# Seven-product gate, sixteen weight slots and a reordered expert stage in one hybrid encoder layer

### What is the reference?

```python
D_MODEL, SEQ, N_EXPERTS, TOP_K, D_FF_EXPERT, PLE_DIM = 2048, 256, 32, 2, 512, 256   # float32 throughout
...
h = h + jnp.concatenate([attn_out, conv_out], axis=-1) @ w_o[i]
hn = rms_norm(h, g_ffn[i])
h = h + hierarchical_moe(hn, w_group[i], b_group[i], w_expert[i], b_expert[i], w1[i], w3[i], w2[i])
gate = jax.nn.sigmoid(rms_norm(h, g_ple[i]) @ w_ple_gate[i])
h = h + gate * (p[i] @ w_ple_proj[i])
...
# in hierarchical_moe: combine is (tokens, experts), zero but for the two experts chosen
for e in range(N_EXPERTS):
    hid = jax.nn.silu(t @ w1[e]) * (t @ w3[e])
    out = out + combine[:, e:e + 1] * (hid @ w2[e])
```

### Which lines change?

The weight ring has 16 slots; 14 are its own and the last two lie in the part of the activation buffer `xT` that the gathered tokens do not use. The expert loop has two pairs in its body. In a pair, the transposes of the SiLU products stand between the second and the third part of the next gather, and all four scatters of a pair, save the last pair's, follow the last w2 block. The wait for `xg` ahead of the w2 products stays where it was. The count of tokens is read before the last pair, and one branch holds the last pair with all further passes, another the last pair alone. The gate computes every 2x2 arrangement of 128x128 by 128x512 blocks in seven products in place of eight (the Strassen-Winograd form): VectorE forms four combinations of the activations per step of a half (kept for both halves) and four of the weights per step, and merges the seven sums at the end of each half. Its weight ring has eight slots. The transfers of the attention bias are issued by ScalarE in place of GpSimd.

```diff
-RING = 12
+RING = 16
+RING_OWN = 14
+GATE_RING = 8
...
-        ring = sb("ring", [P, RING, ROW])
+        ring = sb("ring", [P, RING_OWN, ROW])
         h = sb("h", [P, T, D])
         xn = sb("xn", [P, T, D])
-        xT = sb("xT", [P, KT, S])
-        att = sb("att", [P, 3, HEADS, S])
+        xa = sb("xa", [P, (KT + 3 * HEADS) * S])
...
+        gate_t = [xn[:, 0, :].rearrange("p (j n) -> p j n", j=4), xn[:, 1, :].rearrange("p (j n) -> p j n", j=4),
+                  ring[:, 8, :].rearrange("p (j n) -> p j n", j=4)]
+        gate_s = ring[:, 10:12, :].rearrange("p a n -> p (a n)").rearrange("p (j b s) -> p j b s", j=4, b=8)
+        gate_u = ring[:, 12:14, :].rearrange("p h (j n) -> p h j n", j=4)
+        gate_o = [y.rearrange("p (j n) -> p j n", j=4), work[:, 0:2048].rearrange("p (j n) -> p j n", j=4)]
...
+        ENDS = (1, 6, 2, 7, 5, 3, 4)
+        gate_bank = [{p: j for j, p in enumerate(ENDS)}, {p: (7, 0, 1, 2, 3, 4, 5)[j] for j, p in enumerate(ENDS)}]
+        BLOCKS = ((0, 0), (1, 1), (0, 1), (1, 0))
+        def gate_step_used(eng, n):
+            if n % 8 < 6:
+                eng.wait_ge(s_gate, 6 * (n // 8) + n % 8 + 1)
+            else:
+                eng.wait_ge(s_gate_p, 7 * (n // 8) + 7)
+        def ended(half, p):
+            return 7 * half + ENDS.index(p) + 1
...
+        def slots(slot, n):
+            if slot < RING_OWN:
+                return ring[:, slot:slot + n, :].rearrange("p u f -> p (u f)")
+            at = (KT // 2) * S + (slot - RING_OWN) * ROW
+            return xa[:, at:at + n * ROW]
...
+            def load_moe(ii, j, arrived):
+                slot = j % RING
+                pair = 2 * ii + j // PAIR_UNITS % 2 if isinstance(ii, int) else ii * 2 + j // PAIR_UNITS % 2
+                sp.dma_start(slots(slot, TWO), moe_source(pair, j % PAIR_UNITS)).then_inc(arrived[slot], 16)
+            def load_turn(s, arrived, used, ii, js):
+                for j in js:
+                    sp.wait_ge(s["unit"], CREDIT + TURN * (used + ii) + (j - RING + TWO))
+                    if j < TURN:
+                        load_moe(ii, j, arrived)
+                    else:
+                        load_moe(ii + 1, j - TURN, arrived)
+            def load_turns(s, arrived, used):
+                with nc.sync.Fori(0, TURNS - 1) as ii:
+                    load_turn(s, arrived, used, ii, range(RING, TURN + RING, TWO))
+                load_turn(s, arrived, used, TURNS - 1, range(RING, TURN - RING, TWO))
+            def load_end(s, arrived, used):
+                load_turn(s, arrived, used, TURNS - 1, range(TURN - RING, TURN, TWO))
...
+                elif u < RING_OWN:
+                    sp.wait_ge(s_dense, DENSE_END)
                 else:
-                    sp.wait_ge(s_dense, DENSE_END)
+                    sp.wait_ge(s_log, 1)
+                    sp.wait_ge(s_ple, 8)
                 load_moe(0, u, moe_in)
...
+            with nc.sync.If(count > SLOTS):
+                load_end(main, moe_in, 0)
...
+            with nc.sync.If(count < SLOTS + 1):
+                load_end(main, moe_in, 0)
             for n in range(KT):
-                slot = n % RING
-                if n < RING:
+                slot = n % GATE_RING
+                if n < GATE_RING:
                     sp.wait_ge(main["unit"], CREDIT + PAIR_UNITS * PAIRS - RING + n + 1)
                 else:
-                    sp.wait_ge(s_gate, n - RING + 1)
-                if n == 0:
-                    with nc.sync.Fori(1, PASSES) as turn:
-                        with nc.sync.If(count > SLOTS * turn):
-                            sp.wait_ge(over["unit"], CREDIT + PAIR_UNITS * PAIRS * turn)
-                            sp.sem_inc(s_passes, 1)
+                    gate_step_used(sp, n - GATE_RING)
...
+            act.wait_ge(s_lag, 1)
+            act.dma_start(bias_dram.rearrange("q g n -> g q n"), lag_bias[:].unsqueeze(1).to_broadcast([HEADS, P, LAGS]))\
+               .then_inc(s_lag_dram, 16)
...
-            for b in range(0, 8, 2):
+            with nc.scalar.If(count > SLOTS):
+                experts(main, PAIRS - 1)
+                with nc.scalar.Fori(1, PASSES) as turn:
+                    with nc.scalar.If(count > SLOTS * turn):
+                        with nc.scalar.Fori(0, PAIRS) as i:
+                            experts(over, PAIRS * (turn - 1) + i)
+                        act.wait_ge(over["add"], CREDIT + 8 * PAIRS * turn)
+                        act.sem_inc(s_passes, 1)
+            with nc.scalar.If(count < SLOTS + 1):
+                experts(main, PAIRS - 1)
+            act.wait_ge(main["add"], CREDIT + 8 * PAIRS)
+            for b in range(8):
                 xT_evac(2, R_PLE, b)
-            act.wait_ge(main["add"], CREDIT + 8 * PAIRS)
-            for t in range(T):
-                act.wait_ge(s_sq, T + 4 + t)
-                nc.scalar.activation(work[:, 0:2048], h[:, t, :], ACT.Square, accum_out=ss[:, 2 + t:3 + t]).then_inc(s_sq, 1)
-            row_norm(2)
+                if b in (1, 2):
+                    t = b - 1
+                    act.wait_ge(s_sq, T + 4 + t)
+                    nc.scalar.activation(work[:, 0:2048], h[:, t, :], ACT.Square, accum_out=ss[:, 2 + t:3 + t]).then_inc(s_sq, 1)
+                if b == 2:
+                    row_norm(2)
...
+                act.wait_ge(s_gate_p, ended(half, 1))
+                nc.scalar.activation(gate_u[:, half, 0, :], ps[:, gate_bank[half][1], :], ACT.Copy).then_inc(s_gate_p1, 1)
+                for j, (t, c) in enumerate(BLOCKS):
+                    act.wait_ge(s_gate_c, 4 * half + j + 1)
+                    g = gate_o[half][:, 2 * t + c, :]
+                    nc.scalar.activation(g, g, ACT.Sigmoid, scale=ss[:, 6 + t:7 + t]).then_inc(s_gate_act, 1)
...
+            def gate_right(n):
+                dve.wait_ge(gate_in[n % GATE_RING], 16 * (n // GATE_RING + 1))
+                if n >= 3:
+                    gate_step_used(dve, n - 3)
+                unit = ring[:, n % GATE_RING, :]
+                rows, t = unit.rearrange("p (k n) -> p k n", k=2), gate_t[n % 3]
+                link(nc.vector.tensor_tensor(t[:, 0:2, :], rows[:, :, 512:1024], unit[:, 0:1024].rearrange("p (k n) -> p k n", k=2),
+                                             ALU.subtract))
+                link(nc.vector.tensor_tensor(t[:, 2, :], rows[:, 1, 512:1024], t[:, 0, :], ALU.subtract))
+                nc.vector.tensor_tensor(t[:, 3, :], t[:, 2, :], rows[:, 1, 0:512], ALU.subtract).then_inc(s_gate_t, 1)
+            def gate_left(b):
+                dve.wait_ge(s_xT_act, 16 + 2 * b + 2)
+                a11, a12 = xT[:, 2 * b, 0:P], xT[:, 2 * b + 1, 0:P]
+                a21, a22 = xT[:, 2 * b, P:S], xT[:, 2 * b + 1, P:S]
+                link(nc.vector.tensor_tensor(gate_s[:, 0, b, :], a21, a22, ALU.add))
+                link(nc.vector.tensor_tensor(gate_s[:, 1, b, :], gate_s[:, 0, b, :], a11, ALU.subtract))
+                nc.vector.tensor_tensor(gate_s[:, 2, b, :], a11, a21, ALU.subtract).then_inc(s_gate_s, 1)
+                nc.vector.tensor_tensor(gate_s[:, 3, b, :], a12, gate_s[:, 1, b, :], ALU.subtract).then_inc(s_gate_s, 1)
+            def gate_merge(half):
+                u, o, bank = gate_u[:, half], gate_o[half], gate_bank[half]
+                dve.wait_ge(s_gate_p1, half + 1)
+                dve.wait_ge(s_gate_p, ended(half, 6))
+                link(nc.vector.tensor_tensor(u[:, 1, :], ps[:, bank[6], :], u[:, 0, :], ALU.add))
+                dve.wait_ge(s_gate_p, ended(half, 2))
+                nc.vector.tensor_tensor(o[:, 0, :], ps[:, bank[2], :], u[:, 0, :], ALU.add).then_inc(s_gate_c, 1)
+                dve.wait_ge(s_gate_p, ended(half, 7))
+                link(nc.vector.tensor_tensor(u[:, 2, :], ps[:, bank[7], :], u[:, 1, :], ALU.add))
+                dve.wait_ge(s_gate_p, ended(half, 5))
+                link(nc.vector.tensor_tensor(u[:, 3, :], ps[:, bank[5], :], u[:, 1, :], ALU.add))
+                nc.vector.tensor_tensor(o[:, 3, :], ps[:, bank[5], :], u[:, 2, :], ALU.add).then_inc(s_gate_c, 1)
+                if half:
+                    final(half, 0)
+                dve.wait_ge(s_gate_p, ended(half, 3))
+                nc.vector.tensor_tensor(o[:, 1, :], ps[:, bank[3], :], u[:, 3, :], ALU.add).then_inc(s_gate_c, 1)
+                if half:
+                    final(half, 1)
+                dve.wait_ge(s_gate_p, ended(half, 4))
+                nc.vector.tensor_tensor(o[:, 2, :], u[:, 2, :], ps[:, bank[4], :], ALU.subtract).then_inc(s_gate_c, 1)
+            def final(half, j):
+                t, c = BLOCKS[j]
                 c0 = half * 1024 + c * 512
-                dve.wait_ge(s_gate_act, b + 1)
-                g = xn[:, t, c0:c0 + 512]
+                dve.wait_ge(s_gate_act, 4 * half + j + 1)
+                g = gate_o[half][:, 2 * t + c, :]
                 link(nc.vector.tensor_tensor(g, g, ple[:, t, c0:c0 + 512], ALU.mult))
```

(208 more changed lines are left out.)

83 lines of the change are left out of this document (22 added, 61 removed).

### What did one profiled run look like?

One profiled execution on the slowest core, in us unless ns is written; L12 is line 12 of the kernel. 1 busy time (PEld: TensorE's weight loads), 2 busy tenths in 40 slices (PEclk: granted clock), 3 DMA queues, 4 the chain that ended last, 5 costly groups with the idle time before them and its releaser, 6 DMA issues.

```text
span 1570.1 us, 20085 instructions
## 1 busy us (share of the span) xinstructions
PE 1532.2 (98%) x8498; PEld 898.7 (57%) x8498; DVE 304.0 (19%) x582; ACT 192.0 (12%) x355; POOL 16.1 (1%) x29
## 2 busy tenths in 40 slices
PE   7999999999999999999999999999999999998998
PEld 3344588886444755645645645645655655653443
DVE  1006244105403111111111111111112112011011
ACT  1101111100003010110110111011011011011200
POOL 0001100000000000000000000000000000000000
PEclk9999999999999999999999999999999999999999
DMA  9723633554435799999999999999999999999500
GB/s 323 297 83 121 194 121 121 197 168 178 138 130 215 296 429 429 428 428 429 428 430 429 428 428 429 428 430 429 428 427 429 428 430 429 428 426 423 225 27 27
DMA packets 45408, 498.84 MB, mean 318 GB/s; under 512 B 5448, under 2 KB 5608, under 8 KB 14144
## 3 DMA queue, kind: packets, MB, share of 16 engines
q1 hardware_dynamic: 43488, 492.85, 76.7%
q0 software_dynamic: 976, 2.63, 0.9%
q10 hardware_dynamic: 912, 2.90, 0.5%
HBM read 494.68 MB, written 3.67 MB: 317 GB/s over the span
## 4 chain that ended last, share of the span: by engine, by line
PE 93%; DMA 4%; issue 1%; DVE 1%; ACT 0%; SPq 0%; ACTq 0%
PE ps L1260 27%; PE ps L1281 14%; PE ps L1107 11%; PE ps L1094 8%; PE ps L1242 8%; PE ps L1224 7%; PE ps L1147 7%; PE ps L1321 7%; DMA ring<-in_w_in 3%; DMA ring<-in_moe 1%; PE ps L1017 1%; PE ps L970 1%; ACT work L576 0%; PE ps L1033 0%; PE ps L1209 0%
## 5 line engine op out<-in xcount | busy, mean ns | idle before, releaser
L1260 PE MATMUL ps<-ring,xT 128*64 128x256 f32 x4096 | 445.6, 380 | 0.0
L1260 PEld LDWEIGHTS ps<-ring,xT 128*64 128x64 f32 x4096 | 292.8, 137 | 148.2 <-issue 2.7
L1281 PE MATMUL ps<-ring,work 128*64 128x512 f32 x1024 | 230.6, 597 | 13.7 <-ACT work L576 12.9
L1094 PE MATMUL ps<-ring,xT 128*128 128x512 f32 x384 | 169.5, 602 | 4.4 <-DMA ring<-in_w_in 3.3
L1107 PE MATMUL ps<-xT,ring 128*128 128x256 f32 x768 | 171.7, 380 | 0.0
L1281 PEld LDWEIGHTS ps<-ring,work 128*64 128x64 f32 x1024 | 76.1, 137 | 153.9 <-issue 136.0
L1107 PEld LDWEIGHTS ps<-xT,ring 128*128 128x128 f32 x768 | 143.4, 191 | 18.3
L916 DVE TENSOR_TENSOR h<-ps,h 128x512 f32<-128x512 f32 x128 | 88.5, 692 | 280.7 <-PE ps L1242 280.7
L1094 PEld LDWEIGHTS ps<-ring,xT 128*128 128x128 f32 x384 | 73.7, 194 | 96.4 <-issue 92.2
L1242 PE MATMUL ps<-bias,work 128*128 128x512 f32 x256 | 122.7, 612 | 0.0
L1224 PEld LDWEIGHTS ps<-work,xn 128*128 128x128 f32 x1024 | 115.6, 192 | 6.3 <-issue 6.3
(11 more groups left out here) (174 smaller groups left out, 500.8 us busy)
## 6 DMA issues: line engine op xcount, KB each, us to landing
ring<-in_moe SPq DMA_DIRECT2D x192, 2048.0 KB, 16.2
ring<-in_w_in SPq DMA_DIRECT2D x32, 768.0 KB, 4.3
ring<-in_w_in SPq DMA_DIRECT2D x16, 1024.0 KB, 28.8
ring<-in_wo SPq DMA_DIRECT2D x16, 1024.0 KB, 4.8
ring<-in_gate SPq DMA_DIRECT2D x16, 1024.0 KB, 22.9
ring<-in_w_in SPq DMA_DIRECT2D x16, 512.0 KB, 3.8
xT<-in_xT SPq DMA_DIRECT2D x4, 512.0 KB, 9.3
h<-in_x SPq DMA_DIRECT2D x2, 1024.0 KB, 44.5
```

What stands on the lines that cost most here:

```text
L1094: m = nc.tensor.matmul(ps[:, b, :], xT[:, k, t * P:(t + 1) * P], w[:, n * 512:(n + 1) * 512], start=(k == 0), stop=(k == KT - 1))
L1260: m = nc.tensor.matmul(ps[SLOTS * half:SLOTS * (half + 1), 2 + 2 * e + w, 0:SUB], xg[:, k, SLOTS * e:SLOTS * (e + 1)], rows[:, kk, SUB * h ...
L1281: m = nc.tensor.matmul(ps[SLOTS * e:SLOTS * (e + 1), 4 + c, :], hidT[:, e, k % 2, SLOTS * (k // 2):SLOTS * (k // 2 + 1)], rows[e][:, k, :] ...
```

### How fast was the old version?

| | us |
|---|---|
| median of 3 runs | 1570.2 (1570.09 to 1570.98) |
| the profiled execution, its own time | 1571.87 |
| its span in the trace | 1570.1 |
| TensorE busy | 1532.2 (98%) |
| VectorE busy | 304.0 (19%) |
| ScalarE busy | 192.0 (12%) |
| mean DMA throughput | 318 GB/s |
| gate matmuls (L1321), busy | 110.7 |

### What happened to the run time?

Slower: a run takes 0.93% more time than it did.

The changed kernel takes 1587.1 us (median of 4 runs, 1584.32 to 1588.62), the kernel before, beside it, 1570.6 us: a ratio of 1.0093, 95% interval [1.0079, 1.0107]. It is 0.9% slower, and the forecast was 0.9% faster. The profiled execution took 1584.32 us, with a span of 1582.5 us against 1570.1 us before, so the two traces show 12.4 us of the difference.

A forecast was written before the change was run, and what follows sets the result against it. The prediction took TensorE, busy 98% of the span, as the bound where the change acts. Its terms, -1.5 -13.8 -7.0 +2.5 +3.1 +3.0, summed to -13.7 us, giving 1556.5 us, range 1550 to 1562.

The forecast's parts named there:

- strongest way to a slower kernel: First half of the gate: VectorE's combinations take twice the estimate and set the pace, about 1576 us; slower given 0.04.
- branch ahead of the last pair: Expert loop: the branch now stands before the last pair and gives back 2.5 us.
- expert pairs and slots: Expert stage: moved transposes and four more slots together 2.4 us less, of which 1.5 us was kept.
- gate stage, last add to end: Gate: product saving 13.8 us and earlier start 7.0 us, against a 3.1 us bubble and 3.0 us more tail; -14.7 us.
- The wait ahead of the w2 products only changes its releaser: Each expert pair: ScalarE's copy leaves the path, the wait for xg on VectorE's 0.69 us evacuation stays; 0.1 us a pair.
- Four more slots: Expert weight ring: they remove at most the 0.8 us wait in the last pair.
- the case that the wait ahead of the w2 products vanished: Expert pairs: the 0.85 us waits go, TensorE gains 13 us until full DMA engines hold it; about 1547 us.
- The gate: Gate stage: seven products for eight and an earlier start save 13.8 and 7.0 us; bubble and tail cost 3.1 and 3.0.
- The products' busy time: Gate products on TensorE: the seventh-product form saves an eighth of 110.7 us, 13.8 us.
- From the last add of the experts to the first product: Before the gate: of 9.4 us, 6.1 behind branches, an add and a copy remain; 7.0 us less.
- TensorE's wait for VectorE's combinations in the first step: Gate's first step: two weight combinations and an activation combination come before product 5, a bubble of 3.1 us.
- From the last product's modelled end to the end of the span: Kernel's end: merges and finals of the last blocks queue on VectorE, each 0.69 us; 3.0 us more tail.

### Why was the prediction wrong?

The prediction said 1556.5 us, 14 us faster. Measured were 1587.1 us, 16.5 us slower. **The main cause is the length of TensorE's loop body.** With two pairs in it, every jump back to its start stops TensorE for about 4 us and drops its clock. In the changed kernel six jumps back cost 28.6 - 4.9 = 23.7 us of standing still, and the w1 and w3 products behind them took 28.88 to 30.36 us in place of 27.78, 10.8 us in all: 34.5 us. The kernel before with nothing but a two-pair body on TensorE grew from 1572.2 to 1614.3 us; the changed kernel with TensorE's pairs written out took 1554.5 us, and with one pair in the body 1558.0 us.

The step that failed is a term left at nothing: the sum has no cost for doubling TensorE's loop body, and that cost measured 34.5 us, more than the 31.9 us that the pairs, the gate and the earlier start gained together. The prediction read the diff for waits, products and buffers. It did price a branch, from the 6.1 us behind the old branches, and took 2.5 us for the one ahead of the last pair; that one measured 6.7 us. It did not ask what a jump costs when its target must be brought in. Its strongest way to a slower kernel was a VectorE too slow for its new combinations of weights and activations; VectorE kept up, and in the gate it stood waiting for TensorE between its weight combinations, 0.55 us and more at a time.

What the runs show of the mechanism: a body of one pair holds 406 matmul records and as many weight loads, 812 in all, and is jumped back over without a stop and with 0.39 MB of instructions moved in the whole run; two pairs, 1624 records beside waits and register instructions, bring 1.39 MB and a stop at each jump. The second pair of the same body begins without one, though its waits are computed from the same registers, and so does the pair behind the loop's last turn. With the pairs written out 1.13 MB came in and none of the six stops was there. The instruction queue dates it: it brought nothing during 816 us of one-pair turns, nine packets of 16 KB in every turn of two pairs that a jump back began, six or seven for two pairs written out, and exactly one packet inside each stop. So it is neither the volume nor the register arithmetic but the jump back to code that is no longer held. What the two or three packets more per turn hold is not shown; code behind the end of the body, brought in vain ahead of the jump, is a guess. The length at which the stops begin lies between the two bodies and was not measured.

The Trainium skill, in "Runtime: NRT & Kernel Launch", section "Instruction fetch mechanics", says that TensorE's instruction memory holds 128 KiB, 2048 instructions, filled in blocks of 256 by sequential prefetch, and that a taken branch whose target is not in the held window waits for a fetch. The stops at the long body, each with one packet of 16 KB in it, and the straight run without them agree. The 1624 records alone are fewer than 2048, and the waits and register instructions beside them were not counted, so no run here tests the figure of 2048. The same section speaks of a window of two pages; the one-pair body, 812 instructions at the least, is longer than two blocks of 256 and was jumped back over without a stop, so for TensorE the measurement decides for a larger one.

The terms, in spans of the two traces:

| step | forecast | measured | how |
|---|---|---|---|
| jumps back over the long body | 0 | +34.5 | 23.7 stopped, 10.8 slow |
| branch ahead of the last pair | +2.5 | +6.7 | 4.9 stopped, then 29.60 for 27.78 |
| transposes that head a pair, at the low clock | 0 | +3.0 | 0.44 to 0.69 for 0.22, seven times |
| expert pairs and slots | -1.5 | -10.7 | 15 pairs of 57.67 for 58.32, the last 1.1 shorter, 0.8 of it a wait for weights |
| gate stage, last add to end | -14.7 | -15.3 | 111.0 for 126.3 |
| start of the expert stage | 0 | -5.9 | 510.64 for 516.58 |

They sum to +12.3 of the +12.4 us. With stops and slow stretches taken out, the first pair of a body took 57.77 us (511.03 to 568.80) and the second 57.57 (1297.93 to 1355.50), 57.67 over fifteen; 58.32 is the mean of the old kernel's first fifteen.

Without the jumps back over a long body the changed kernel comes near the forecast of 1556.5 us: 1554.5 us with the pairs written out, 1558.0 with one pair in the body and 12 slots. That is luck in part. The pairs gave 10.7 us where 1.5 were counted, and the start 5.9 where none were, while the branch cost 4.2 us more and new waits for expert weights took 4.5 to 7.8 us.

- **The wait ahead of the w2 products only changes its releaser: right.** It was 0.82 to 0.85 us for ScalarE's copy and is 0.98 and 0.78 us in turn, for VectorE's last evacuation. From the start of the gather to the w2 products a pair took 8.67 to 8.71 us before and takes 8.83 and 8.63, so the 0.1 us a pair that was counted for it does not show.
- **All four scatters of a pair behind its last w2 block: not priced.** The w2 products and scatters took 21.55 us up to the next pair's first transpose (670.00 to 691.55) and take 20.85 (1334.27 to 1355.12) where no stop follows. Each change between the narrow w2 products and the wide scatters went with a gap in the weight loads (0.81 and 0.76 us where the rest have 0.24 to 0.29), and there are fewer changes now. The 0.70 us are what made a pair 0.65 us shorter on average; that the gaps are their cause is read from the rows and was not run alone.
- **Four more slots: counted as the 0.8 us wait in the last pair; more without the stops.** The changed kernel's trace shows no wait for expert weights; the stops give the DMA engines the time. Without the stops the waits for weights are 7.8 us with 12 slots and one pair in the body (1558.0 us), and 4.5 us with 16 and the pairs written out (1554.5 us). The two kernels differ in more than the slots, so the 3.5 us between them are not the slots' alone. Full DMA engines hold TensorE back there; the prediction named that limit, but for the case that the wait ahead of the w2 products vanished, which it did not.
- **The gate: right, with each part within 1 us.** The products' busy time fell by 13.0 us for 13.8 forecast (110.7 to 97.7). From the last add of the experts to the first product 9.4 us became 1.7, 7.7 less for 7.0 forecast. TensorE's wait for VectorE's combinations in the first step was 2.6 us for 3.1 forecast. From the last product's modelled end to the end of the span 5.0 us became 7.4, for 3.0 more forecast.
- **The start of the expert stage, 5.9 us earlier: missed.** The transfers of the attention bias were moved from GpSimd to ScalarE. Alone, this made the kernel before 3.6 us faster (0.9977 [0.9968, 0.9986]): the 3.3 us wait for `w_in`, with the slow stretch behind it, went, and the stage began 4.0 us earlier. The changed kernel's other 2 us were not isolated; about 1 is the first wait of all, for the load of `table`, which ran from 6.1 to 7.6 us between the kernels.

### What carries over to other kernels?

Price every jump of a loop by the length of its body: look for "issue" ahead of the body's first instruction and at the packets of the instruction queue in a window inside the loop, none where the body is held (one pair, 812 records) and nine a turn where it was not (two pairs, 1624 records). To get an even number of slots or steps, write the work out straight or keep the body short; on TensorE a stop of 4 us also cost about 2 us of slow products here. When an order is changed to hide one wait, look for the next wait at the same point: here the copy went and an evacuation of the same length stood behind it.

### What did the runs show of the hardware?

- A straight run of 14 pairs on TensorE was supplied with instructions at full DMA load (427 GB/s) without a stop of microseconds, at 0.15 us more a pair than in a one-pair loop; the same pairs as seven turns of a two-pair body cost 34.5 us in stops and slow products.
- The instruction queue brought one 16 KB packet inside each stop, and none during 816 us of turns over a one-pair body.
- A branch over another copy of the last pair and the further passes cost TensorE 4.7 to 4.9 us in three kernels, and the w1 and w3 products behind it ran 1.8 to 2.7 us longer.
- Moving 2.5 MB of bias transfers from GpSimd's queue to ScalarE's shortened the landing of the `w_in` loads that were in flight beside them from 28.8 to 13.7 us (median). The moment of issue and the packets changed with the queue, so which of them did it is open.
